# Two-block decoder: the forget-gate group first in block 2's mixer, and VectorE's splits one step later

## The diff under test

The vf group becomes the first of the mixer in the plan of loads and in every engine's loop; the forget gate's task is spread over more steps beside the qkb group; the wait for the norm's factor moves from `qkb_task` to `fox_gate`; fine-grained stepping starts one group earlier. In `Lane`, halves still to be split form a list, and VectorE (`late`) splits none of them when a piece is taken in fine stepping, but one at each step after it.

```diff
-    def __init__(self, pieces, split):
+    def __init__(self, pieces, split, late=False):
...
         i = self.piece
         assert self.pieces[i][0] == key, (self.pieces[i][0], key)
-        self.rest()
+        self.rest(2)
         while self.cut < min(i + WR, len(self.pieces)):
-            self.split(self.cut, 0)
-            self.second = self.cut
-            if not self.fine:
-                self.rest()
+            self.halves += [(self.cut, 0), (self.cut, 1)]
+            self.rest(2 if not self.fine else 0 if self.late else 1)
             self.cut += 1
...
-    def rest(self):
-
-        if self.second is not None:
-            self.split(self.second, 1)
-            self.second = None
+    def rest(self, n=1):
+
+
+        for _ in range(min(n, len(self.halves))):
+            self.split(*self.halves.pop(0))
...
-        for name, c0, n in (("qkb", 1536, 512), ("vf", 2048, 260), ("qa", 0, 512), ...
+        for name, c0, n in (("vf", 2048, 260), ("qkb", 1536, 512), ("qa", 0, 512), ...
...
             def fox_gate(l):                      # TensorE
-                yield
+                for _ in range(3):
+                    yield
...
             def qkb_task(l):                      # TensorE and VectorE
-                for _ in range(4):
+                for _ in range(2):
                     yield
...
             for l in range(2):                    # TensorE; the same order in ScalarE and VectorE
-                for kp, t in group(("in2", l, "qkb"), 512, banks=(2, 3)):
+                for kp, t in group(("in2", l, "vf"), 260):
                     if (kp, t) == (0, 0):
                         if l == 0:
                             half(("nm", 0), XN, 1, (tg.at(1), None))
                         else:
                             half(("nm", 1), X, 1, (xadd.at("pg", 0, 1, 1), None))
+                free[4], free[5] = lfe.at(l, 0), lfe.at(l, 1)
+                lane.side.append(fox_gate(l))
+                lane.tick()
+                lane.fine = True
+                for kp, t in group(("in2", l, "qkb"), 512, banks=(2, 3)):
                     if (kp, t) == (1, 0):
                         task = begin(qkb_task(l))
                 free[2], free[3] = e2.at(l, "qkb", 0), e2.at(l, "qkb", 1)
+                lane.side.append(attend2(l))
                 lane.side.insert(0, task)
                 lane.tick()
-                for kp, t in group(("in2", l, "vf"), 260):
-                    pass
-                free[4], free[5] = lfe.at(l, 0), lfe.at(l, 1)
-                lane.side.append(attend2(l))
-                lane.side.insert(0, fox_gate(l))
-                lane.tick()
-                lane.fine = True
...
-            lane = Lane(PIECES, split)
+            lane = Lane(PIECES, split, True)      # VectorE
...
                 dve.wait_ge(*own.now())           # VectorE's fox_gate
+                step = own.now()
+                yield
+                dve.wait_ge(*step)
                 dve.wait_ge(*fl.at(l))
                 dve.tensor_tensor(y, x, z, ALU.subtract).then_inc(*lf.inc(l))
+                yield
+                yield
                 dve.wait_ge(*fxc.at(l))
```

More of the change, by code:

```diff
@@ L75 @@
 class Lane:
-    def __init__(self, pieces, split):
-        self.pieces, self.split = pieces, split
+    def __init__(self, pieces, split, late=False):
+        self.pieces, self.split, self.late = pieces, split, late
         self.piece = self.cut = 0
-        self.side, self.flags, self.fine, self.second = [], set(), False, None
+        self.side, self.flags, self.fine, self.halves = [], set(), False, []
     def take(self, key):
@@ L215, in plan @@
     for l in range(2):
-        for name, c0, n in (("qkb", 1536, 512), ("vf", 2048, 260), ("qa", 0, 512), ("ka", 512, 512), ("va", 1024, 512),
+        for name, c0, n in (("vf", 2048, 260), ("qkb", 1536, 512), ("qa", 0, 512), ("ka", 512, 512), ("va", 1024, 512),
                             ("qkc", 2308, 512), ("vgc", 2820, 512)):
@@ L481, in program @@
         (lame, rth), (lama, lamd, rtl) = (par_a.part(x) for x in ("lame", "rth")), (par_v.part(x) for x in ("lama", "lamd", "rtl"))
-        e2 = sig("e2", 2, ("qkb", "vf", "qa", "ka", "va", "qkc", "vgc"), 2)
+        e2 = sig("e2", 2, ("vf", "qkb", "qa", "ka", "va", "qkc", "vgc"), 2)
         H2X = ("qb", "kb", "qa", "ka", "qkc")
@@ L1781, in fox_gate @@
                     act.wait_ge(*acc(("in2", l, "vf"), t))
+                    if t == 0:
+                        act.wait_ge(*(rsd.at("nm", 1) if l else rs0.at(0)))
                     act.mul(VB[:, t, :], PS[:, 4 + t, 0:256], rs[:, t:t + 1]).then_inc(*e2.inc(l, "vf", t))
+                yield
                 z = LF[:, 16:24]
@@ L1791, in qkb_task @@
                     act.wait_ge(*acc(("in2", l, "qkb"), t))
-                    if t == 0:
-                        act.wait_ge(*(rsd.at("nm", 1) if l else rs0.at(0)))
                     act.mul(QB[:, t, :, 0:64], PS[:, 2 + t, 0:256].rearrange("p (h d) -> p h d", h=4), rs[:, t:t + 1])
@@ L1962, in scalar @@
             for l in range(2):
-                for i, kp, t in lane.up(("in2", l, "qkb")):
+                for i, kp, t in lane.up(("in2", l, "vf")):
                     if (kp, t) == (0, 0):
@@ L1969, in scalar @@
                             norm(("nm", 1), xadd.at("pg", 0, 1, 1), None)
+                lane.side.append(fox_gate(l))
+                lane.tick()
+                lane.fine = True
+                for i, kp, t in lane.up(("in2", l, "qkb")):
                     if (kp, t) == (1, 0):
                         task = begin(qkb_task(l))
+                lane.side.append(attend2(l))
                 lane.side.insert(0, task)
                 lane.tick()
[L1974 to L1979, removed]
                 for name, to in (("qa", QAT), ("ka", KAT)):
```

## The program it belongs to

```python
def hybrid_mixer(xn, w_in, b_forget, ..., w_out, layer_idx):
    proj = xn @ w_in
    qa, ka, va, qb, kb, vb, fb, qc, kc, vc, gc = jnp.split(proj, ...)
    ...
    log_f = jax.nn.log_sigmoid((fb + b_forget).astype(jnp.float32))
    cum = jnp.cumsum(log_f, axis=1).transpose(0, 2, 1)
    o_b = causal_block_attention(split_heads(qb, FOX_HEADS), split_heads(kb, FOX_HEADS),
                                 split_heads(vb, FOX_HEADS), FOX_DIM ** -0.5, cum)
    ...
    return jnp.concatenate([o_a, o_b, o_c], axis=-1) @ w_out

def second_block(x, ...):
    for i in range(DEPTH):
        xn = rmsnorm(h, norm_mix[i])
        h = h + hybrid_mixer(xn, w_in[i], ...)
        ...
```

## Baseline

| what | value |
|---|---|
| time, median of 3 | 2450.72 us |
| the profiled execution's own time | 2449.14 us |
| its span | 2447.8 us |
| TensorE (PE) busy | 2404.7 us, 98% |
| VectorE (DVE) busy | 1757.1 us, 72% |
| ScalarE (ACT) busy | 1493.6 us, 61% |
| granted clock, 965 to 980 us (gate, layer 1) | 0.89 |
| granted clock, 940 to 965 us (norm, layer 1) | 0.93 |
| granted clock, 1320 to 1335 us (gate, layer 2) | 1.00 |
| spacing of matmuls, 512 and 260 columns | 0.23 and 0.12 us |

### One profiled run, no edit

One profiled execution on the slowest core, in us unless ns is written; L12 is line 12 of the kernel. 1 busy time (PEld: TensorE's weight loads), 2 busy tenths in 40 slices (PEclk: granted clock), 3 DMA queues, 4 the chain that ended last, 5 costly groups with the idle time before them and its releaser, 6 DMA issues.

```text
span 2447.8 us, 29336 instructions
## 1 busy us (share of the span) xinstructions
PE 2404.7 (98%) x11568; PEld 1999.8 (82%) x11568; DVE 1757.1 (72%) x2125; ACT 1493.6 (61%) x1946; POOL 80.4 (3%) x105
## 2 busy tenths in 40 slices
PE   8999999999999999999999999999999999999998
PEld 7888888888888887778888788888888888888886
DVE  5655655566456555565455569999999999999997
ACT  5355544544555445554446557787778777777775
POOL 0000000000000000020000100000000000000000
PEclk9999999999999999999999999999999999999999
DMA  8454565554536554345554369999999999999992
GB/s 286 139 176 133 172 243 189 177 165 139 178 131 200 185 189 155 121 141 177 185 189 155 121 211 375 394 395 375 389 376 383 380 384 379 387 376 381 382 390 97
DMA packets 267946, 612.00 MB, mean 250 GB/s; under 512 B 12400, under 2 KB 17366, under 8 KB 267804
## 3 DMA queue, kind: packets, MB, share of 16 engines
q1 hardware_dynamic: 263324, 594.31, 68.6%
q0 software_dynamic: 4320, 15.49, 1.6%
q10 hardware_dynamic: 160, 0.27, 0.0%
HBM read 599.26 MB, written 11.01 MB: 249 GB/s over the span
## 4 chain that ended last, share of the span: by engine, by line
PE 91%; DVE 4%; ACT 3%; issue 1%; DMA 0%; POOL 0%; SPq 0%; ACTq 0%; DVEq 0%
PE PS L745 25%; PE PS L747 25%; PE PS L746 25%; PE PS L731 2%; PE PS L737 2%; PE PS L732 2%; DVE WL L2086 2%; PE PS L803 1%; PE PS L848 1%; PE PS L1278 1%; ACT WH L1554 1%; PE PS L812 1%; PE PS L932 1%; PE PS L918 1%; PE PS L887 1%
## 5 line engine op out<-in xcount | busy, mean ns | idle before, releaser
L2086 DVE TENSOR_TENSOR WL<-raw,WH 128x1024 fp32r<-128x1024 f32 (+2 forms) x796 | 930.6, 1211 | 351.2 <-ACT WH L1554 343.4
L1554 ACT CAST WH<-raw 128x1024 fp32r<-128x1024 f32 (+2 forms) x796 | 792.3, 1043 | 279.5 <-PE PS L747 277.8
L745 PE MATMUL PS<-WH,XTH 128*128 128x512 f32 (+2 forms) x2184 | 863.4, 395 | 0.0
L747 PE MATMUL PS<-WH,XTL 128*128 128x512 f32 (+2 forms) x2184 | 845.9, 387 | 0.0
L746 PE MATMUL PS<-WL,XTH 128*128 128x512 f32 (+2 forms) x2184 | 844.0, 386 | 0.0
L747 PEld LDWEIGHTS PS<-WH,XTL 128*128 128x128 f32 x2184 | 410.2, 188 | 85.2
L745 PEld LDWEIGHTS PS<-WH,XTH 128*128 128x128 f32 x2184 | 410.8, 188 | 80.9 <-issue 2.7
L746 PEld LDWEIGHTS PS<-WL,XTH 128*128 128x128 f32 x2184 | 411.1, 188 | 77.8
L2086 DVE TENSOR_TENSOR WL<-AR,WH 128x1024 fp32r<-128x1024 f32 x334 | 391.5, 1221 | 26.7 <-ACT WH L1554 26.0
L1554 ACT CAST WH<-AR 128x1024 fp32r<-128x1024 f32 x334 | 334.2, 1051 | 66.2 <-PE PS L747 66.1
L745 PE MATMUL PS<-WH,HTH 128*128 128x512 f32 x706 | 275.6, 390 | 1.4 <-DVE HTL L2694 1.4
(11 more groups left out here) (324 smaller groups left out, 1821.5 us busy)
## 6 DMA issues: line engine op xcount, KB each, us to landing
raw<-in_w_in SPq DMA_DIRECT2D x92, 1024.0 KB, 5.3
raw<-in_moe_w_gate SPq DMA_DIRECT2D x57, 1024.0 KB, 7.7
raw<-in_moe_w_up SPq DMA_DIRECT2D x57, 1024.0 KB, 7.8
AR<-in_moe_w_down SPq DMA_DIRECT2D x57, 1024.0 KB, 8.0
AR<-in_moe_w_gate SPq DMA_DIRECT2D x55, 1024.0 KB, 7.9
AR<-in_moe_w_up SPq DMA_DIRECT2D x55, 1024.0 KB, 8.0
raw<-in_moe_w_down SPq DMA_DIRECT2D x55, 1024.0 KB, 8.2
raw<-in_w_up SPq DMA_DIRECT2D x32, 1024.0 KB, 5.5
```

The costliest lines, as they stand in the source:

```text
L745: pe.matmul(o, lh, rh, start=start, stop=False, skip_group_check=True)
L747: return pe.matmul(o, ll, rh, start=False, stop=stop, skip_group_check=True)
L1554: act.copy(WH[:, i % WR, c], slots[s][:, c]).then_inc(*wh.inc(i, h))
L2086: dve.tensor_tensor(WL[:, i % WR, c], slots[s][:, c], WH[:, i % WR, c].bitcast(F32), ALU.subtract).then_inc(*wl.inc(i, h))
```

## On the chip

Run time stayed within half a per cent, down by 0.31%.

The changed kernel takes 2442.4 us (median of ten runs, 2441.24 to 2444.38); the kernel before took 2450.36 us beside it. The ratio is 0.9969, 95% interval 0.996 to 0.9977: 8 us, or 0.31%, faster. The profiled execution took 2442.02 us, with a span of 2440.7 us.

The account below looks back on a forecast made before the run. TensorE, busy 98% of the span, was taken to bound the kernel. From 2450.7 us, 5.5 us removed, 5.4 us added and 3.7 us won by the late split gave 2447 us, range 2441 to 2453.

Parts of the forecast that it names:

- about cancel: Block 2's norm and gate: the new order removes 5.5 us of waits and low clock and adds 5.4 us.
- The slower outcome that was allowed for: Norm's wait drops the clock for longer and late splits keep TensorE waiting for weights: 2456 us; no own chance given.
- the late split's gain in the attention: Block 2's attention: splitting one step behind ends VectorE's waits for ScalarE's casts; about 1.9 us per layer, 3.7 us in all.
- all of this should go: Block 2's forget gate: TensorE's waits for logarithm and cumulative sum (3.9 us) and first-layer low clock (1.6 us) vanish.
- That wait grows by about 2.6 us: First layer's norm, before the second half's transposes: shorter group and longer splits lengthen TensorE's 0.91 us wait; lower clock 1.5 us.
- about 1.3 us: Second layer's norm: added cost of about 1.3 us, as the sum of the residual comes 0.9 us too late.
- Block 1's attention has next to no TensorE idle to win: Block 1's attention: the split one step behind gains next to nothing there; all 3.7 us come from elsewhere.

## Review

### Why the prediction was right, and where it was off

The forecast was 2447 us within 2441 to 2453 us; measured were 2442.4 us. The direction and the cause it named for the net gain hold; one term was sized at half of what it is, and one step at the norm was left out. The time lies 1.4 us above the lower end of the range, so it owes something to the range's width. The larger part of the chance, 0.68, lay on a change within 0.3%; the measured 0.31% (interval 0.23 to 0.40%) is on that border.

The main cause of the 8 us is VectorE's late split. In the kernel before, VectorE stood 24.9 us of the first layer's attention behind ScalarE's casts of the weights, with the softmax work behind it in its queue; in the kernel after no such wait is left there. In one such step of the kernel before the scores started only after a wait of 2.10 us for the cast and the 1.23 us subtraction that stood ahead of them. The Trainium skill, page "Perfetto Trace Analysis", section "Tensor Engine Instruction (MATMUL, LD_WEIGHTS)", says that VectorE and ScalarE are strict FIFO. The trace agrees with that. The attention shrank from 71.05 to 67.16 us in the first layer and from 72.75 to 68.71 us in the second. With the new order kept and the late split taken out, the attention took 71.06 and 72.74 us and the whole kernel 2449.12 us, the time of before (ratio 0.9999, interval 0.999 to 1.0008); with the late split alone the attention took 67.05 and 68.65 us, and the kernel 2444.35 us (0.9979, 0.997 to 0.9988).

That the new order's gains and costs "about cancel", 5.5 us against 5.4 us in the forecast, held for the total: with the order alone the kernel was 0.3 us faster, within the noise. The slower outcome that was allowed for, 2456 us with TensorE kept waiting for late weights, did not come: the largest wait of TensorE for VectorE's low halves is a single one of 4.5 us, before and after.

**The term that was mis-sized: the late split's gain in the attention, "about 1.9 us back per layer, 3.7 us in all".** It measured 3.89 and 4.04 us, 7.9 us in all. The forecast counted mainly the visible wait of 1.53 us before one group of transposes. The lag showed in several places. TensorE's idle time in the attention fell from 4.93 to 1.76 us in the first layer and from 5.50 to 2.25 us in the second: besides the wait of 1.53 us, the wait before the first turned scores fell from 1.07 to 0.33 us, and two waits of about 0.35 us and one of 0.26 us went. The other 0.7 to 0.8 us per layer came off TensorE's busy time for the same work (66.12 to 65.40 us, and 67.25 to 66.46 us), at a granted clock of 1.00 in both; why is open. In the first layer 0.39 us came back behind the attention: there a late split of 1.22 us (from 1061.99 us) stands ahead of VectorE's low half of the mixer's output, and TensorE waits for it.

**"With the 512-column group in between, all of this should go" (the gate's waits and the low clock behind them, 3.9 and 1.6 us): nearly.** Gone are the second layer's wait, both waits for the cumulative sum and the low clock behind them. In the first layer 1.06 us of the 1.75 us stay. The gate's first step on VectorE (projection times the norm's factor, plus the bias) needs that factor, which came at 966.14 us (965.50 before), when the vf products were already done (the last of them started at 963.36 us). ScalarE's scaling of vf, which the same step waits for, ran from 966.40 to 967.24 us, and on VectorE two splits of 2.35 us together (from 967.54 us) still stood ahead of it: it began at 969.81 us. A run of the changed kernel in which VectorE multiplied the norm's input by its gain ahead of the two splits of the next piece had the factor at 963.33 us, 2.8 us earlier, and TensorE at the gate as much earlier; the wait was still 1.05 us. So it hangs on the chain between factor and gate, 6.5 us in both runs; what it would be without the splits that stand in that chain was not measured.

**"That wait grows by about 2.6 us, and a lower clock costs about 1.5 us more" (the wait at the norm, first layer): right in kind, the wait somewhat longer.** It grew by 3.14 us, from 0.91 to 4.05 us, and the clock fell: eight transposes took 1.73 instead of 1.09 us, and the granted clock from 956 to 966 us was 0.83 instead of 1.00. Multiplying by the gain ahead of the two splits cut the wait to 1.90 us and kept the clock (the whole kernel took 2439.11 us), which shows that most of the growth was those splits. From these transposes to the eleventh matmul behind them it was 3.69 us at the low clock and 2.13 us in that run, so the clock cost 1.56 us.

**Left out: the same swap pays one step earlier.** The piece split ahead of the first half of the norm's input is now the narrow one (1.31 us for its two halves instead of 2.36 us). In the kernel before, TensorE waited there like this:

```profile
948.66 1.35 PE L803 MATMUL PS<-CF,XN 128*128 128x128 f32 x8 [2.11 <-DVE XN L2327]
```

The wait fell from 2.11 to 1.42 us, and the low clock behind it (eight transposes in 1.35 us) did not come. In all three traces with the new order the wait is 1.42 us and the transposes take 1.09 us; in the trace with the late split alone they are 2.11 and 1.66 us. Over the first layer's stretch of norm and gate TensorE's idle time grew from 5.38 to 6.52 us, but its busy time fell from 51.24 to 49.86 us, with the granted clock at 0.97 instead of 0.94. So the stretch ended 0.24 us shorter, where the forecast's terms for it (3.85 us taken away, 4.1 us added) gave about 0.2 us longer.

**Second layer, the cost at the norm, "about 1.3 us": less.** TensorE's wait for the residual's sum is 0.81 us, near the forecast 0.9; norm and gate together end 0.47 us shorter, where the terms gave 0.3.

"Block 1's attention has next to no TensorE idle to win" held: from 500 to 940 us TensorE was busy 437.84 us before and 437.84 us after, although VectorE's waits for casts from 660 to 700 us fell from 12.6 to 2.8 us. There the waits were hidden; in block 2 they were not.

The late split alone gave 5.0 us, the order alone 0.3 us, both together 8.0 us. The intervals of 5.0 and 8.0 overlap, and much of the gap goes with the clock. The eleven executions with the late split alone had a mean granted clock of 0.995 to 0.999, on average 0.9967; the 21 of the kernel before beside them had 0.9980 on average, and the ten with the whole change 0.9978. At an equal clock of 0.997 the late split alone took 2443.61 to 2444.43 us (four executions) and the kernel before 2451.09 to 2451.55 us (six), some 7.4 us more; at 0.998 it was one execution of 2442.35 us against a median of 2449.74 us. So the late split by itself is worth more than its median shows, and with the new order less of it goes to the low clock: the order ends the gate's waits in the second layer and cuts them from 2.35 to 1.06 us in the first. Why the clock fell more often with the late split alone than in the kernel before, which has the same waits at the gate, stays open.

### What to carry to other kernels

When one engine's share of a pair of steps follows another engine's share (a cast, then a subtraction), put the second share one step behind in its own queue: work that needs neither then no longer stands behind the wait. Here it paid only where that work was what TensorE waited for: the same shift took waits of VectorE away in both blocks, and gained time in one. Before a narrow group is put where a wide one hid a latency, look at which split stands ahead of the latency's own work; moving the gain's product in front of it cut a wait from 4.05 to 1.90 us.

### What the runs showed of the hardware

The same waits at the gate (1.0 and 0.6 us) left the clock up in the second layer of one execution of the kernel before, and down in that of one with the late split alone, where TensorE has the same instructions: eight transposes took 1.04 and 1.89 us. Where the clock was down (granted clock 0.50 from 950 to 952 us in the kernel before), matmuls of 512 columns started 0.43 us apart instead of 0.23 us. The Trainium skill, page "TensorE: Matmul & The Clock Gate", section "What's actually happening", knows two levels, 1.2 and 2.4 GHz. The granted clocks of 0.50 and 1.00 agree with that, and the two spacings nearly, at a ratio of 1.9.

The length of the last wait alone did not tell whether the clock fell. Behind a wait of 2.11 us it was low in the kernel before; behind one of 1.90 us it stayed up when the gain's product came first; and in that same execution it was low behind a wait of 0.82 us (eight transposes in 1.39 us, granted clock 0.50 from 1060 to 1062 us).
